# A hybrid SSD and conformer layer on eight cores: recurrent states of both directions side by side, and another order of the work inside a scan step

## The chip, the cores and the metric

The kernel runs on the 8 NeuronCores of one Trainium2 chip. Every core works on its own two context sequences of 256 tokens and one latent sequence of 1024 tokens, 1536 tokens in all, with the same program and no exchange between cores. The metric is the device time in microseconds of the slowest core, as a median over runs.

A core has five engines with a queue of instructions each, which meet only at semaphores: PE (matmul, writes the 8 PSUM banks of 128 x 512 f32), DVE (vector), ACT (activation functions), POOL (GpSimd) and SP (here it only issues DMAs). An instruction that waits holds up everything behind it in its own queue.

## The reference, cut to what matters

Two layers. The change lies in layer 0, in its Mamba-2 mixer, which has 4 groups of 4 heads of 64 channels, and a state of 128 per channel. Per direction (forward `f`, backward `b`) and chunk of 128 tokens:

```python
acs = cumsum(dt * a_neg)                       # inside a chunk
y_diag = einsum(cb, lmat, xdt)                 # lmat = exp(acs_i - acs_j)
chunk_states = einsum(bm, exp(acs_end - acs), xdt)
def step(h, inp):                              # chunk_decay = exp(acs_end)
    dec, st = inp
    return h * dec[..., None, None] + st, h
h_final, h_in = lax.scan(step, h0, (chunk_decay, chunk_states))
y_off = einsum(cm, exp(acs), h_in)             # the carried part
y = y_diag + y_off                             # then + D * x, * silu(z), grouped RMS norm
```

Context sequences start from zero states and their last states are outputs; the latent sequence starts from given states. Before the scan, x, B and C pass a depthwise convolution of width 4. Layer 0 has a second branch, a conformer convolution, and then an output projection with a layer norm; layer 1 is a gated MLP with position mixing.

## The kernel before

The 1536 tokens of a core are 12 chunks of 128 (0 and 1, 2 and 3: the context sequences; 4 to 11: the latent one). Setup, the conformer branch and tables of exponents come first. Then comes one loop, `for n in range(-13, 51)`, that every engine's function walks with its own share of the work, and that does two things at once: chunk n of the scan (48 chunks: 4 groups times 12), and the **fill** of the next group (its projections, convolution, transposes into token order, gates, and its states). I call n mod 12 the **step**; group `a = n // 12 + 1` is filled while group `a - 1` is scanned. Twelve steps are a **cycle**. Group 0 is filled with no scan beside it, group 3 is scanned with no fill beside it (the tail). After the loop come the output projection of layer 0 and layer 1.

What a step holds, by the lines of the profile:

- `chunk_front`: in steps 0, 4 and 8 the matmul C*B (L525) of a block of four chunks, which DVE masks (L1177); in every step two matmuls of exponents (L531), which ACT turns into exponentials (L806) and DVE multiplies into the matrices MT (L1184).
- `chunk_carried`: the matmuls E (L540) and off (L546, states times C), ACT's exponential of E (L813), and DVE's product of both (L1203), which frees PSUM bank 6 for the next off.
- `chunk_y`: the matmuls of the chunk before (L557, L563), which need MT and xdt (POOL, L1438).
- Per block of four chunks: `block_y` on DVE (L1210), `block_gate` on POOL (L1452), the squares on ACT (L831), a matmul that sums them (L571), `block_rstd` on ACT (L839, L841), `block_out` on DVE (L1218), and a store of SP.
- Fill: `raw` (L470, tiles of eight 512-column matmuls, read by ACT L776 or L779), `conv4` (L481, L484, read by ACT L790 with Silu), `tokens` (L495, read by DVE L1143), `gate_z` (L503, read by ACT L798 with Silu). They share the two PSUM banks 0 and 1 with E, as a ring: a tile waits until the tile two turns before it has been read.
- States: position k of 12 in a group's scan order stands for one chunk per direction. POOL weights x (`end_weights`, L1431), PE makes both directions' contribution in bank 7 (L514), ACT copies the state so far to bf16 for the off matmuls (L822), DVE multiplies it with the decay in place (L1153) and adds the contribution (L1164). All of that is done per direction, so 2 ACT copies, 2 products and 2 sums for a k. `states_at(n)` puts k = 0 in step 9, 1 in step 10, 2 and 3 in step 11, and two each in steps 0 to 3. The two states of a step stand directly behind each other in every queue.

The order in a step is written out by hand and is the order of each queue. On PE it is: front, fill, carried, y, sum of squares, third tokens tile, states, gate tiles, and in step 11 the next group's first raw tile. On ACT: front, fill's reads, carried, states, squares, rstd, gates. On DVE: front, tokens, carried, block_y, third tokens, states, block_out.

## Time and profile before

Median of three runs: 1376.35 us (1375.05 to 1468.91).

| | value |
|---|---|
| profiled execution, its time | 1382.68 us |
| its span (first to last instruction, slowest core) | 1380.8 us |
| spans of the eight cores | 1367.9 to 1380.8 us |
| mean granted TensorE clock, by core | 0.875 to 0.882 |
| PE, DVE, ACT, POOL busy | 74%, 51%, 34%, 36% |
| first exponent matmul of chunk 0 | 426.7 us |
| first exponent matmul of chunk 36 | 802.6 us |
| last `block_out` ends | 881.4 us |

The profile is of the slowest core. Busy shares are averages over stages with different limits, so the scan has to be read on its own: it runs from 426.7 to 881.4 us, a third of the span.

### The profile page before, as it was taken

The page shows a single profiled execution, that of the slowest core. Times are in us where ns is not written, and L with a number is a line of the kernel's source. Part 1 is how long each engine was busy: PE and PEld are TensorE (multiplying, and loading weights), DVE is VectorE, ACT ScalarE, POOL GpSimd, SP SyncE. Part 2 cuts the span into 40 slices and gives each one's busy share as a digit, 9 for nine tenths or more (in the row PEclk, how much of TensorE's full clock was granted, in tenths as well). Part 3 has the DMA queues.
Part 4 walks back from the last instruction along what each step waited for, and adds up shares of the span by engine and source line. Part 5 has one row for each costly group of instructions (what it writes and reads, how often), then busy time and mean ns, then how long its engine had stood idle before and what let it go on. Part 6 is the DMA issues. An engine that isn't in the chain of part 4 may idle for free.

```text
span 1380.8 us, 18801 instructions; the slowest of 8 cores (1367.9 to 1380.8 us)
## 1 busy us (share of the span) xinstructions
PE 1016.4 (74%) x5715; PEld 490.9 (36%) x5715; DVE 705.9 (51%) x1071; ACT 468.8 (34%) x798; POOL 503.2 (36%) x450
## 2 busy tenths in 40 slices
PE   0476888965367666667667746478888899999995
PEld 0233445542123332223223312133444444444442
DVE  4134366431555445733653396254555655555675
ACT  2112223221464455436554644213333411111222
POOL 1006754742574136413731454233223200000376
PEclk9888899988688788779978955599999999999998
DMA  9936666687551101201010134483221973441143
GB/s 178 224 91 127 128 126 138 143 162 186 122 136 40 35 12 22 53 12 25 26 39 17 33 75 119 95 223 124 92 92 10 249 123 47 51 54 19 49 150 122
DMA packets 102958, 130.17 MB, mean 94 GB/s; under 512 B 42088, under 2 KB 85608, under 8 KB 98768
## 3 DMA queue, kind: packets, MB, share of 16 engines
q0 software_dynamic: 36032, 48.21, 23.1%
q1 hardware_dynamic: 66832, 80.78, 18.7%
q8 instruction: 50, 0.82, 0.2%
q14 instruction: 44, 0.36, 0.1%
HBM read 141.79 MB, written 35.38 MB: 128 GB/s over the span
## 4 chain that ended last, share of the span: by engine, by line
PE 51%; issue 12%; DVE 11%; DMA 9%; ACT 8%; POOL 6%; SPq 2%; DVEq 0%; POOLq 0%; ACTq 0%
PE ps L682 12%; PE ps L629 12%; PE ps L470 5%; PE ps L379 5%; DMA arena<-wbr 4%; PE ps L649 3%; POOL arena L1352 3%; PE ps L503 2%; DMA arena<-ada 2%; DMA arena<-ltD 2%; PE ps L531 1%; PE ps L403 1%; PE ps L484 1%; ACT arena L806 1%; ACT arena L813 1%
## 5 line engine op out<-in xcount | busy, mean ns | idle before, releaser
L629 PE MATMUL ps<-arena 128*128 128x512 bf16 x768 | 173.3, 385 | 19.4 <-DMA arena<-ltD 18.4
L682 PE MATMUL ps<-arena 128*128 128x512 bf16 x768 | 173.5, 378 | 3.5 <-DVE arena L1310 3.5
L379 PE MATMUL ps<-arena 128*128 128x512 bf16 x576 | 136.9, 395 | 24.5 <-DMA arena<-wbr 16.4
L1510 POOL TENSOR_TENSOR arena<-arena 128x1024 f32<-128x1024 f32 x24 | 56.8, 2367 | 194.9 <-ACT arena L903 194.9
L629 PEld LDWEIGHTS ps<-arena 128*128 128x128 bf16 x768 | 75.9, 99 | 115.4 <-issue 26.4
L470 PE MATMUL ps<-arena 128*128 128x512 bf16 x384 | 114.0, 461 | 4.0 <-DVE arena L1110 2.8
L1061 DVE SCALAR_TENSOR_TENSOR arena<-arena,ps 128x256 bf16<-128x256 f32 (+1 forms) x32 | 57.3, 1883 | 109.8 <-ACT arena L732 103.4
L1184 DVE SCALAR_TENSOR_TENSOR arena<-arena 128x512 bf16<-128x512 f32 x96 | 69.0, 759 | 85.7 <-ACT arena L806 83.4
L682 PEld LDWEIGHTS ps<-arena 128*128 128x128 bf16 x768 | 72.5, 97 | 83.5 <-issue 3.6
L649 PE MATMUL ps<-arena 128*128 128x512 bf16 x384 | 88.5, 383 | 17.0 <-ACT arena L918 17.0
L1445 POOL TENSOR_TENSOR arena<-arena 128x512 f32<-128x512 f32 x24 | 31.1, 1296 | 177.8 <-DVE arena L1203 165.6
L379 PEld LDWEIGHTS ps<-arena 128*128 128x128 bf16 x576 | 57.0, 101 | 99.0 <-issue 40.1
L1203 DVE TENSOR_TENSOR arena<-ps,arena 128x512 f32<-128x512 f32 x48 | 33.0, 688 | 104.5 <-ACT arena L813 62.1
L1352 POOL TENSOR_TENSOR arena<-arena 128x640 bf16<-128x640 f32 x64 | 84.4, 1369 | 0.0
L939 ACT ACTIVATE arena<-ps 128x512 f32<-128x512 f32 x48 | 28.8, 600 | 143.4 <-PE ps L682 143.4
L1318 DVE TENSOR_TENSOR arena<-ps,arena 128x512 f32<-128x512 f32 x48 | 33.3, 694 | 69.7 <-PE ps L682 63.3
L470 PEld LDWEIGHTS ps<-arena 128*128 128x128 bf16 x384 | 42.5, 115 | 71.3 <-issue 46.3
L1153 DVE TENSOR_TENSOR arena<-arena 128x256 f32<-128x256 f32 x72 | 64.4, 935 | 4.5 <-ACT arena L822 4.5
L1250 DVE TENSOR_TENSOR arena<-ps,arena 128x512 f32<-128x512 f32 x48 | 33.3, 693 | 65.0 <-PE ps L629 39.6
L1345 POOL DMA_DIRECT2D arena<-wug x16 | 14.1, 882 | 141.6 <-PE ps L673 121.3
L1431 POOL TENSOR_TENSOR arena<-arena 128x256 bf16<-128x256 bf16 x88 | 60.6, 714 | 13.0 <-PE ps L514 13.0
L514 PE MATMUL ps<-arena 128*128 128x256 bf16 x88 | 20.0, 316 | 61.1 <-DVE arena L1164 44.2
(190 smaller groups left out, 1790.4 us busy)
## 6 DMA issues: line engine op xcount, KB each, us to landing
arena<-ada POOLq DMA_DIRECT2D x12, 1024.0 KB, 10.9
arena<-xin SPq DMA_DIRECT2D x16, 512.0 KB, 14.0
arena<-wout POOLq DMA_DIRECT2D x8, 1024.0 KB, 12.5
arena<-wug POOLq DMA_DIRECT2D x16, 512.0 KB, 5.7
cD<-arena SPq DMA_DIRECT2D x8, 784.0 KB, 5.7
arena<-cD SPq DMA_DIRECT2D x8, 784.0 KB, 5.4
arena<-wbr POOLq DMA_DIRECT2D x8, 768.0 KB, 14.5
arena<-ltD SPq DMA_DIRECT2D x12, 512.0 KB, 4.3
```

What stands on the lines that cost most here:

```text
L379: m = e.matmul(b, w[:, k, j * 128:(j + 1) * 128], hT[:, k, tb * 512:(tb + 1) * 512], start=(k == 0), stop=(k == 7))
L470: m = e.matmul(b, S1[:, k, jt * 128:(jt + 1) * 128], hT[:, k, tb * 512:(tb + 1) * 512], start=(k == 0), stop=(k == 7))
L629: m = e.matmul(b, V[:, c, kt, :] if L_ else ltt[c % 3][:, kt, :], w[:, k, :], start=(kt == 0), stop=(kt == 15))
L649: m = e.matmul(b, hT[:, k, c * 128:(c + 1) * 128], wv[vb][:, k, :], start=(k == 0), stop=(k == 7))
L682: m = e.matmul(b, w[:, k, (1 - j) * 128:(2 - j) * 128], hT[:, k, tb * 512:(tb + 1) * 512], start=(k == 0), stop=(k == 7))
L1061: a = e.scalar_tensor_tensor(u[:, :, o:o + w // 8].rearrange("p q j -> p j q"), bA2[i % 2][:, so:so + w].rearrange("p (j q) -> p j q", q=8 ...
L1153: e.tensor_tensor(v464(hs[d][s]), v464(hs[d][s]), Etab[:, c, 1, hsl].unsqueeze(2).broadcast_to([128, 4, 64]), ALU.mult).then_inc(*up("dve_ ...
L1184: e.scalar_tensor_tensor(MT[d][i % 2], L[di].rearrange("p (r i) -> p r i", r=4), 1.0, CBm[d][:, q * 128:(q + 1) * 128].unsqueeze(1).broadc ...
L1250: e.tensor_tensor(otmp[nh], ps[bank_of[("out", L_, c, nh)]], gate_b[:, r, sl], ALU.mult).then_inc(*up("dve_out", "read", ("out", L_, c, nh)))
L1352: e.tensor_tensor(T2[ct % 2][:, g, :].rearrange("p (w c) -> p w c", c=16), wtab[:, ct * 8 + g, :].unsqueeze(2).broadcast_to([128, 40, 16]) ...
L1431: t = e.tensor_tensor(v464(xdd[k % 2][:, i, :]), v464(sets[g % 2]["x_tok"][:, o[k][1], :]), bc_p(wdd[:, o[k][1], hsl]), ALU.mult)
L1510: e.tensor_tensor(xt[c % 3], xh[c % 3], lnp["lng"], ALU.mult).then_inc(*up("pool_ln", "lnout_g", L_, c))
```

## The change

1. **States side by side.** One tile holds the states of both directions. One ACT copy (`hand_on`), one DVE product and one DVE sum of 512 elements replace two each of 256. The product goes from one tile to another (`state_at`), so it no longer waits for the copy of the same k, but for the copy that last read its target. The decays are laid out in that order once, in the tables (`Tdec`, 22 small DVE copies), in the place of `dtA`.
2. **Kept once.** The bf16 states `h_in` have one buffer for all groups and not two. So the copies of k = 1 and k = 4 wait for the off matmuls of the group before.
3. **Other steps for the states.** Two each in steps 9, 10, 11, 0 and 1, and one in step 2. The first stands directly behind the front, the second behind the fill. ACT's copies have a table of their own (`copies_at`): those of k = 4 to 7 come in step 0, behind the fill's reads.
4. **Tokens in whole banks.** Eight transposes fill a bank, then four, with one DVE copy each: two tiles for three.
5. **Order in a step.** Carried part and y come directly behind the front, and the fill behind them. DVE's carried part of chunk n moves to the start of step n + 1. The blocks' chain moves later: block_y and the gate to the step after, the squares to step 2, 6 and 10, their sum and rstd to steps 3, 7 and 11, block_out and the store to steps 0, 4 and 8. The sum of squares is now the first thing on PE in its step. The loop ends at 52.

```diff
+        diagA = A.bf(16 * 128)...
+        hs = [A.f32(512).rearrange("p (d x) -> p d x", d=2) for _ in range(4)]
...
+        h_in = A.bf(2 * NT * 256).rearrange("p (d k x) -> p d k x", d=2, k=NT)
...
+        Tdec = dtA.rearrange("p c (g x) -> p c g x", g=4)
...
-        rst = t2
+        rst = A.f32(512)
...
+        state_at = lambda k: hs[{0: 0, 1: 1, 2: 0, 3: 2}.get(k, k % 2)]
         def states_at(n):
             a, st = n // 12 + 1, n % 12
+            if 0 <= a < 4 and 9 <= st:
+                return [(a, k) for k in (2 * (st - 9), 2 * (st - 9) + 1)]
+            if 1 <= a <= 4 and st < 3:
+                return [(a - 1, k) for k in (6 + 2 * st, 7 + 2 * st) if k < NT - 1]
+        def copies_at(n):
+            a, st = n // 12 + 1, n % 12
+            if 0 <= a < 4 and 9 <= st < 11:
+                return [(a, 2 * (st - 9) + 1)]
+            if 1 <= a <= 4 and st < 3:
+                return [(a - 1, k) for k in ((4, 5, 6, 7), (8, 9), (10, 11))[st]]
...  PE
             for n in range(-13, 52):
+                if n >= 7 and n % 4 == 3:
+                    block_squares((n - 7) // 12, (n - 7) % 12 // 4)
                 if 0 <= n < 48:
                     chunk_front(n)
+                for g, k in states_at(n)[0:1]:
+                    state(g, k)
+                if 0 <= n < 48:
+                    chunk_carried(n)
+                if 1 <= n <= 48:
+                    chunk_y(n - 1)
                 if 0 <= a < 4:
                     if st == 0:
                         raw(a, 0, 1)
...
                 if 0 <= a < 4 and st == 8:
                     tokens(a, 2)
+                for g, k in states_at(n)[1:2]:
                     state(g, k)
...  ACT
+            def hand_on(g, k):
+                if g and k == 1:
+                    e.wait_ge(*of("off", g - 1, 3))
+                elif g and k == 4:
+                    e.wait_ge(*of("off", g - 1, 11))
+                e.wait_ge(*(of("h0", g) if k == 4 else of("h", g, k - 1)))
+                e.activation(h_in[:, :, k, :], hs[3] if k == 4 else state_at(k - 1), AF.Copy)...
...  (order: front, rstd, carried, fill's reads, copies, squares, gates)
...  DVE, in the tables
+                for i, d in enumerate("fb"):
+                    for k in range(NT - 1):
+                        t = e.tensor_copy(Tdec[:, k, :, 4 * i:4 * i + 4], Etab[:, chunk_at(d, k), 1, 16 * i:16 * i + 16]...)
...  DVE, state(g, k)
+                H = state_at(k)
...
+                    e.wait_ge(*of("h", g, k - 1))
...
+                    if k in (4, 6, 7, 8, 9, 10):
+                        e.wait_ge(*of("h_in", g, 3 if k == 4 else k - 1))
+                    e.tensor_tensor(H..., (hs[3] if k == 4 else state_at(k - 1))..., Tdec[:, k, g, :]..., ALU.mult)...
+                    e.wait_ge(*of("S", g, k))
+                    e.wait_ge(*of("dec", g, k))
+                    e.tensor_tensor(H..., H..., ps[7], ALU.add)...
...  DVE, the loop
+                if 1 <= n <= 48:
+                    chunk_carried(n - 1)
+                if n >= 5 and n % 4 == 1:
+                    block_y((n - 5) // 12, (n - 5) % 12 // 4)
+                if n >= 8 and n % 4 == 0:
+                    block_out((n - 8) // 12, (n - 8) % 12 // 4)
                 if 0 <= n < 48:
                     chunk_front(n)
+                for g, k in states_at(n)[0:1]:
+                    state(g, k)
```

**PE, from the end of step 11 over step 0 into step 1.** L514 and, after the change, L529 are state contributions; L470 and L486 raw tiles; L525 and L540 C*B; L531 and L546 exponents; L540, L546 and then L555, L561 the carried part; L563 and L578 y. Before:

```order
L514 MATMUL ps<-arena 128x256 x4
L470 MATMUL ps<-arena 128x512 x8
L525 MATMUL ps<-arena 128x128 x4
L531 MATMUL ps<-arena 128x512 x2
L470 MATMUL ps<-arena 128x512 x16
L540 MATMUL ps<-arena 128x128 x4
L546 MATMUL ps<-arena 128x128 x4
L563 MATMUL ps<-arena 64x128 x8
L514 MATMUL ps<-arena 128x256 x4
L531 MATMUL ps<-arena 128x512 x2
```

Now:

```order
L529 MATMUL ps<-arena 128x256 x2
L486 MATMUL ps<-arena 128x512 x8
L540 MATMUL ps<-arena 128x128 x4
L546 MATMUL ps<-arena 128x512 x2
L529 MATMUL ps<-arena 128x256 x2
L555 MATMUL ps<-arena 128x128 x4
L561 MATMUL ps<-arena 128x128 x4
L578 MATMUL ps<-arena 64x128 x8
L486 MATMUL ps<-arena 128x512 x16
L529 MATMUL ps<-arena 128x256 x2
L546 MATMUL ps<-arena 128x512 x2
L529 MATMUL ps<-arena 128x256 x2
```

The pair of states of a step (four matmuls in a row) is taken apart: one stands behind the exponents, one behind the raw tiles.

**ACT, steps 4 and 5 of a cycle.** L806 and L823 are the exponentials of the front, L776, L779 and L793, L796 the reads of raw tiles, L813 and L830 the exponential of E, L831 the squares. Before:

```order
L806 ACTIVATE arena<-ps 128x512 x2
L776 ACTIVATE arena<-ps 128x2x256
L779 ACTIVATE arena<-ps 128x512
L813 ACTIVATE arena<-ps 128x512
L831 ACTIVATE arena<-arena 128x512 x2
L806 ACTIVATE arena<-ps 128x512 x2
```

Now:

```order
L823 ACTIVATE arena<-ps 128x512 x2
L830 ACTIVATE arena<-ps 128x512
L793 ACTIVATE arena<-ps 128x2x256
L796 ACTIVATE arena<-ps 128x512
L823 ACTIVATE arena<-ps 128x512 x2
L830 ACTIVATE arena<-ps 128x512
```

The squares no longer stand ahead of step 5's exponentials.

**ACT, steps 2 and 3.** L838 are the copies of states, L846 the squares, L854 and L856 rstd, L807 the convolution's reads (before: L822, L831, L839, L841, L790). Before:

```order
L806 ACTIVATE arena<-ps 128x512 x2
L779 ACTIVATE arena<-ps 128x512
L813 ACTIVATE arena<-ps 128x512
L822 ACTIVATE arena<-arena 128x256 x4
L806 ACTIVATE arena<-ps 128x512 x2
L790 ACTIVATE arena<-ps,arena 128x512 x6
L813 ACTIVATE arena<-ps 128x512
```

Now:

```order
L823 ACTIVATE arena<-ps 128x512 x2
L830 ACTIVATE arena<-ps 128x512
L796 ACTIVATE arena<-ps 128x512
L838 ACTIVATE arena<-arena 128x2x256 x2
L846 ACTIVATE arena<-arena 128x512 x2
L823 ACTIVATE arena<-ps 128x512 x2
L854 ACTIVATE arena<-ps,arena 128x512
L856 ACTIVATE arena<-arena 128x512
L830 ACTIVATE arena<-ps 128x512
L807 ACTIVATE arena<-ps,arena 128x512 x6
```

The squares stand behind the copies at the end of step 2, and rstd comes between step 3's exponentials and its carried part.

## Rows read from the trace of the kernel before

**Rows 1.** Chain that ended last (page, part 4): share of the span by engine.
```profile
PE 51%; issue 12%; DVE 11%; DMA 9%; ACT 8%; POOL 6%; SPq 2%; DVEq 0%; POOLq 0%; ACTq 0%
```

**Rows 2.** Busy time by stretch: stretch, length, PE, PEld, DVE, ACT, POOL (instructions), clock, DMA.
```profile
551.40:583.20 31.80, 20.44 (x112) 8.37 (x112) 23.06 (x35) 14.35 (x31) 14.62 (x18) 0.81 0.24 51
583.20:598.80 15.60, 10.21 (x58) 4.70 (x58) 6.61 (x12) 9.65 (x15) 2.49 (x2) 0.72 0.07 17
598.80:623.00 24.20, 16.04 (x98) 7.63 (x98) 8.33 (x16) 6.70 (x12) 3.49 (x3) 0.73 0.05 14
623.00:637.80 14.80, 12.81 (x89) 6.17 (x88) 4.92 (x8) 10.88 (x17) 3.31 (x3) 1.00 0.08 19
637.80:651.70 13.90, 7.63 (x49) 3.55 (x48) 7.29 (x11) 5.33 (x8) 7.87 (x8) 0.75 0.33 42
651.70:677.80 26.10, 17.22 (x111) 7.77 (x110) 13.90 (x23) 17.19 (x28) 18.15 (x20) 0.93 0.05 12
551.40:677.80 126.40, 84.35 (x507) 38.19 (x506) 64.11 (x103) 64.09 (x109) 49.92 (x54) 0.82 0.13 27
426.70:802.60 375.90, 251.17 (x1501) 113.56 (x1500) 186.92 (x305) 191.25 (x321) 140.88 (x158) 0.83 0.13 27
802.60:881.50 78.90, 44.03 (x261) 18.58 (x260) 55.63 (x86) 34.03 (x68) 38.39 (x40) 0.50 0.36 85
```

**Rows 3.** PE's waits in one cycle, 551.4 to 677.8 us: total, times, longest.
```profile
PE ps L495 <- DVE arena L1143: 12.8, 3, 6.6
PE ps L514 <- DVE arena L1164: 11.4, 3, 5.5
PE ps L525 <- DVE arena L1164: 4.8, 1, 4.8
```

**Rows 4.** Timeline, steps 4 and 5 of that cycle: start, length, instruction, idle before.
```profile
610.43 2.49 POOL L1452 TENSOR_TENSOR arena<-arena 128x512 f32<-128x512 f32 x2 [12.08 <-DVE arena L1210]
...
613.01 0.63 ACT L831 ACTIVATE arena<-arena 128x512 bf16<-128x512 f32 x1 [0.59 <-POOL arena L1452]
613.54 1.07 ACT L806 ACTIVATE arena<-ps 128x512 f32<-128x512 f32 x2
...
616.07 0.58 PE L495 MATMUL ps<-arena 128*128 128x128 bf16 x4 [6.61 <-DVE arena L1143]
```

**Rows 5.** Timeline, the second state of step 0.
```profile
562.15 0.58 PE L514 MATMUL ps<-arena 128*128 128x256 bf16 x2 [5.48 <-DVE arena L1164]
```

**Rows 6.** Groups of instructions, 400 to 950 us: count, busy, mean ns, idle before.
```profile
L1184 DVE SCALAR_TENSOR_TENSOR arena<-arena 128x512 bf16<-128x512 f32 x96 | 69.0, 759 | 85.7 <-ACT arena L806 83.4 <-DVE arena L1177 1.5 <-PE ps L540 0.5
...
L806 ACT ACTIVATE arena<-ps 128x512 f32<-128x512 f32 x96 | 52.2, 594 | 15.9 <-PE ps L531 13.7 <-DVE arena L1184 2.0
...
L1203 DVE TENSOR_TENSOR arena<-ps,arena 128x512 f32<-128x512 f32 x48 | 33.0, 688 | 104.5 <-ACT arena L813 62.1 <-PE ps L563 31.3 <-PE ps L531 11.0
...
L1164 DVE TENSOR_TENSOR arena<-arena,ps 128x256 f32<-128x256 f32 x72 | 26.8, 411 | 0.0
...
L806 ACT ACT_TABLE_LOAD x10 | 12.8, 1283 | 0.5 <-PE ps L531 0.3
```

**Rows 7.** Single lines (shortest, median, longest ns), and two rows of the timeline at the tables.
```profile
L1153 DVE TENSOR_TENSOR arena<-arena x72: 408/806/2989, 418.9 to 832.0; 128x256 f32<-128x256 f32 x72
...
L980 DVE TENSOR_TENSOR arena<-arena x8: 689/691/886, 80.3 to 108.6; 128x512 f32<-128x512 f32 x8
...
165.15 1.31 DVE L1006 TENSOR_SCALAR arena<-arena 128x32 f32<-128x32 f32 x1
...
242.18 0.17 DVE L993 TENSOR_TENSOR arena<-ps,arena 128x8 f32<-128x8 f32 x1 [1.34 <-PE ps L347]
```

**Rows 8.** Raw and gate tiles: groups in the cycle, and two tiles in the timeline.
```profile
L470 PE MATMUL ps<-arena 128*128 128x512 bf16 x96 | 29.2, 467 | 0.2 <-ACT arena L839 0.2
L503 PE MATMUL ps<-arena 128*128 128x512 bf16 x48 | 12.5, 414 | 2.6 <-ACT arena L839 1.4 <-ACT arena L813 1.2
...
574.80 3.43 PE L470 MATMUL ps<-arena 128*128 128x512 bf16 x8
...
625.66 1.89 PE L470 MATMUL ps<-arena 128*128 128x512 bf16 x8 [0.25 <-ACT arena L839]
```

More of the change, by code:

```diff
@@ L253, in build_nc @@
         dtS = [A.bf(NT * 32) for _ in range(3)]
-        dtR = A.f32(NT * 32)
+        dtR = acsT.rearrange("p c h -> p (c h)")
         SUMS = ("tle", "tge", "tgt", "ones", "tlt")
@@ L813, in chunk_carried @@
                 e.activation(Esb[n % 2], ps[bank_of[("E", g, i)]], AF.Exp).then_inc(*up("act_scan", "read", ("E", g, i)))
-            def state(g, k):
-                if k == 0 and g >= 2:
-                    e.wait_ge(*of("off", g - 2, 11))
-                for i, (d, o) in enumerate((("f", order2), ("b", order1))):
-                    s, c, first, last = o[k]
-                    if not (first and s < 2):
-                        e.wait_ge(*(of("h0", g, d) if first else of("h", g, d, k - 1)))
-                        e.activation(h_in[g % 2][d][:, c, :], hs[d][s], AF.Copy).then_inc(*up("act_scan", "h_in_" + d, g, k))
-                        C.at[("h_in", g, k)] = C.at[("h_in_" + d, g, k)]
+            def hand_on(g, k):
[4 more added lines that the diff above has]
+                e.wait_ge(*(of("h0", g) if k == 4 else of("h", g, k - 1)))
+                e.activation(h_in[:, :, k, :], hs[3] if k == 4 else state_at(k - 1), AF.Copy).then_inc(*up("act_scan", "h_in", g, k))
             def block_squares(g, blk):
@@ L846, in scalar @@
             e.activation(stat[:, 0, :], stat[:, 0, :], AF.Exp, scale=-0.5).then_inc(*up("act_branch", "brstd"))
-            for n in range(-13, 51):
+            for n in range(-13, 52):
                 a, st = n // 12 + 1, n % 12
@@ L850, in scalar @@
                     chunk_front(n)
+                if n >= 7 and n % 4 == 3:
+                    block_rstd((n - 7) // 12, (n - 7) % 12 // 4)
+                if 0 <= n < 48:
+                    chunk_carried(n)
                 if 0 <= a < 4:
@@ L1455, in gpsimd @@
             e.wait_ge(*of("sums", 31))
-            first_columns(0)
+            first_columns()
             diagonal_d(0)
-            for n in range(-12, 51):
+            for n in range(-12, 52):
                 a, st = n // 12 + 1, n % 12
@@ L1502, in gpsimd @@
                 e.dma_start(out=wv[vb], in_=kn(wv_d[vb], 8)).then_inc(*up("d_wv%d" % vb, "wv", vb, by=16))
+            for p in range(2):
+                e.wait_ge(*of("ya", 3, 2, p))
             e.dma_start(out=wsTb, in_=wsT_d.rearrange("p (g i) -> p g i", g=16)).then_inc(*up("d_wsT", "wsTb", by=16))
@@ L1603, in final_state @@
                 for d in "fb":
-                    e.wait_ge(*of("h", g, d, 2 * s + 1))
-                    e.dma_start(out=ho_d[d][s, g], in_=hs[d][s]).then_inc(*up("d_ho%s%d" % (d, s), "stored", g, d, s, by=16))
-            for n in range(-12, 51):
+                    e.wait_ge(*of("h", g, 2 * s + 1))
+                    e.dma_start(out=ho_d[d][s, g], in_=state_at(2 * s + 1)[:, "fb".index(d), :]).then_inc(*up("d_ho%s%d" % (d, s), "stored", g, d, s, by=16))
+            for n in range(-12, 52):
                 a, st = n // 12 + 1, n % 12
```

192 lines of the change are left out of this document (85 added, 107 removed).

## The prediction

> **What bounds the kernel now.** I read the chain of waits first: half of what ended last is PE, and no other engine has more than 11% [rows 1]. But the change touches only the scan, so I went on to the busy times by stretch. The three cycles in which a group is scanned and the next one filled take 375.9 us, 125.3 each; the tail takes 78.9. In the cycle that I took apart (126.4 us) PE works 84.4 and stands idle 42, DVE and ACT are each busy 64, POOL 50 [rows 2]. No engine is full there: PE waits, in the order of its own queue, for chains that run over the other engines. The list of PE's waits names two: tokens tiles that wait for DVE's copy, 12.8 us, and states that wait for the sum before, 11.4 and 4.8 [rows 3]. The reader should also see the granted clock: it is 1.00 in the stretch with few waits and 0.72 to 0.75 behind the long ones [rows 2], which are the two levels of 2.4 and 1.2 GHz mixed. A tile of eight matmuls takes 1.89 at one level and 3.43 at the other [rows 8].
>
> **PE's work without the clock's losses.** The 18 raw and gate tiles of the cycle took 29.2 and 12.5 us; at 1.89 each they are 34.0, so 7.7 less. With about 1 us for the convolution, 84.4 becomes 75.6. The change removes and adds no matmul. So I count each stretch after as work at the high level plus waits, with 0.2 us for each hand-over between engines (my estimate, from the 0.1 between POOL's and ACT's rows in [rows 4]).
>
> **Steps 4 and 5 (24.2 us before).** In step 5 the third tokens tile waits 6.6 us. [Rows 4] show why: ACT does the squares before step 5's exponentials, the squares wait for POOL's gate of 2.5, and DVE's copies stand behind MT, which needs the exponentials. Afterwards squares are not in this place. In step 4 a table load (1.28, [rows 6]) now precedes the exponentials, since Silu ran last: 1.28, then 1.2 for the exponentials (L806), 1.4 for MT (L1184 at its shorter lengths) and about 0.7 for the copy (L1203's length is the nearest) put the first raw tile 2.4 later than PE's own work. Step 5 waits 0.55. Work 13.1, waits 2.9: 16.0, a gain of 8.2.
>
> **Step 8 (13.9).** The same chain: work 6.45, waits 2.4, 8.9; a gain of 5.0.
>
> **Steps 0 to 2 (31.8).** Before, a second state waits for copy, product and sum of the first: 5.5 us in step 0 [rows 5]. Now one sum of 512 costs 0.69 (L1203) for 2 x 0.41 (L1164), and one product at least 0.69 (L980), where two took 0.8 at the least and 1.6 in the median [rows 6, 7]; I take 1.3, because POOL works beside it, between 0.69 and 1.87 (twice the 0.935 that the group's 64.4 us over 72 come to). In step 0 the first state waits for DVE's masks (2.1). The second is no longer behind the first alone: the product of k = 6 must wait for the copies of k = 4 and 5, and these stand on ACT behind the read of the second raw tile. That makes 0.2 + 0.6 + 1.2 + 1.3 + 0.7, less the overlap, 3.75 of waiting at the end of the step. Step 1 waits 1.05, and step 2, where k = 9 has the same dependence, 2.65. Waits 9.5, work 17.2: 26.7, a gain of 5.1.
>
> **Step 3 (15.6).** The cb matmul's wait of 4.8 goes. New: the sum of squares is first on PE, and ACT does the squares behind the last state copy: 2.8. Then rstd stands before the carried part on ACT, and the first two convolution tiles need its banks: 2.5 more. Work 7.9, waits 5.3: 13.2, a gain of 2.4.
>
> **Steps 6 and 7 (14.8).** Here the change costs. The squares follow the read of the last raw tile in step 6, so PE waits 2.3 at the head of step 7, and rstd delays the convolution by 2.5. Work 13.2, waits 4.8: 18.0, a loss of 3.2.
>
> **Steps 9 to 11 (26.1).** States 1, 3 and 5 each wait for DVE, whose MT stands behind ACT's table load and exponentials: 2.5, 3.0 and 4.4 with the bank of the sum of squares. Work 17.7, waits 9.9: 27.6, a loss of 1.5.
>
> **Sum of a cycle.** 110.5 at the high level, with waits of 35 in place of 42. For the clock I add 6 of the 8.7 that it costs now: the wait of 6.6 is gone, but waits of 2.5 to 4 remain before raw tiles in five steps. The step from 9 to 11 shows both: waits up to 3.8 with a clock of 0.93 [rows 2]. So 116.5, or 26.4 us less in three cycles. **Tail**: no fill covers anything; fewer hand-overs in steps 0 to 2 and two steps more at the end, which are short without a scan chunk: 4 less, between 0 and 10. **Lead-in** of group 0: k = 4 and 5 now come in front of chunk 0 with no scan beside them, two times product, sum and hand-over: 3 more (0 to 5). **Tables**: 22 small copies on DVE, at 0.17 (L993) 3.7 us; next to POOL's work a 128x32 operation took 1.31 [rows 7], which makes 28.8. DVE is half idle over the span and can catch up, and POOL runs out of its own work when DVE's results stay away, so I take 2 on the path, nearer to 3.7 than to 28.8, between 0 and 10; the rest is rival 4. SP's queue gets its stores later and before its 16 row loads, POOL's sums stand one step later; both have more than a step of slack, so nothing, and up to 1 us a cycle if the slack is gone.
>
> Together -26.4 - 4 + 3 + 2 = -25.4. Against the profiled execution: 1382.7 to 1357. It lies 6.3 above the median of the runs, so the forecast is **1351** (-1.8%). A measurement of this kernel tells about 2%, 27.5 us, from no change.
>
> The Trainium skill has a rule that speaks against the tables: in "GPSIMD Engine Reference", section 1, Specifications, the SBUF interface of GpSimd is shared with VectorE, and instructions in a two-port mode, as "VectorE: DVE Perf Modes" (Mode 2x_2P) allows an f32 copy from SBUF to SBUF, contend with it. The 1.31 of L1006 and the span from 408 to 2989 ns of L1153 agree. By it the 22 copies would cost up to 28.8; it is rival 4.
>
> **Rivals.**
> 1. *The clock recovers.* With no wait above 4.4 the engine could stay at 2.4 GHz through the cycle. For it: 0.93 and 1.00 in the stretches with short waits. Against: 0.81 in steps 0 to 2, where waits remain. Then a cycle is 110.5: -44.4 - 4 + 5 gives 1333.
> 2. *The new waits are longer.* In six places of a cycle PE now waits for ACT work behind a fill (squares twice, state copies twice, rstd twice). One more microsecond in each makes a cycle 122.5: -8.4 - 4 + 5 gives 1369. For it: L1184 and L1153 take up to three times their shortest when POOL is active. Against: DVE has idle time in all these steps.
> 3. *The clock stays down, and it is slower.* Waits of 2 to 4 us are now in nine of twelve steps, ahead of or between the tiles. If every raw, gate and convolution tile ran at 1.2 GHz, 18 x 1.54 and about 10 for the convolution would be 38 per cycle. It decides from 24 of these 38 on: 134.5 a cycle is 27.6 above now in three. At two thirds (25) a cycle is 135.8: +31.5 - 4 + 5 gives 1409. For it: 0.72 and 0.73 in the middle steps, the tail at 0.50. Against: total idle time falls by a sixth.
> 4. *The decay copies collide with POOL* on the path: 1351 - 2 + 28.8 = 1378. Against: 0.17 for an operation of this size where nothing blocked it, and POOL's own dependence on DVE there.
>
> **How the numbers follow.** My sum 42%, rival 1 20%, rival 2 22%, rival 3 10%, rival 4 6%. Faster by over 2% (below 1348.8): all of rival 1 and some 18 points of my own case, whose bounds reach 12 us to either side: 38%. Slower by over 2%: rival 3, 10%. Within 2%: 52%. The range goes from 1325 (rival 1 with the tail's better bound) to 1382 (rival 4 and its spread), and leaves out rival 3 and some 5% at each end.
>
> **What the next profile would show.** Right: a cycle of 113 to 120 us between first exponent matmuls of two groups; no wait of the tokens tile above 3; step 5 near 7 us; the sum of squares waiting 2 to 3 us for ACT in steps 3 and 7; the second state of step 0 waiting some 4 for DVE; ACT's copies 36 or more of 0.6. Wrong: a clock of 0.9 and more in the cycles (rival 1) or under 0.75 (rival 3); decay copies of over 1 us at the tables (rival 4); waits of over 6 at the squares (rival 2).

## The result: 0.5% faster, where 1.8% was forecast

The changed kernel takes 1375.6 us in the median (1368.6 to 1477.9, 20 runs); the kernel before, on the same chips, 1382.6 (1375.1 to 1468.9, 20 runs). The ratio is 0.9948, 95% interval 0.9929 to 0.9967: a gain of some 7 us, where 25 were forecast. It lies within 2% and in the range, but the size is off by most of its amount. In some executions of every kernel (here those above 1440 us) the cores of one die run at a lower granted clock; the ratios leave these out.

The page of the changed kernel (core 6): span, busy times, granted clock in 40 slices, and the chain that ended last, by engine.

```profile
span 1372.3 us, 18462 instructions; the slowest of 8 cores (1364.2 to 1372.3 us)
PE 1008.9 (74%) x5620; PEld 493.4 (36%) x5715; DVE 717.4 (52%) x1001; ACT 463.1 (34%) x758; POOL 519.6 (38%) x444
PEclk9888999988589997788788755599999999999998
PE 50%; DVE 15%; DMA 13%; issue 9%; ACT 7%; POOL 4%; SPq 1%; DVEq 1%; POOLq 0%; ACTq 0%
```

DVE's share of the chain rose from 11% to 15% [rows 1]. The same stretches as in [rows 2], in the changed kernel's second cycle: steps 0 to 2, 3, 4 and 5, 6 and 7, 8, 9 to 11, the cycle, and the tail.

```profile
550.10:580.70 30.60, 19.90 (x107) 8.46 (x108) 20.88 (x24) 13.55 (x25) 12.15 (x13) 0.83 0.28 50
580.70:591.00 10.30, 8.67 (x55) 4.78 (x56) 4.31 (x5) 7.49 (x12) 2.68 (x2) 0.83 0.11 28
591.00:607.50 16.50, 13.52 (x93) 6.44 (x95) 8.13 (x14) 6.71 (x11) 6.33 (x5) 0.90 0.02 4
607.50:625.30 17.80, 14.37 (x90) 7.08 (x90) 7.05 (x8) 11.73 (x20) 4.98 (x4) 0.90 0.34 45
625.30:634.50 9.20, 5.84 (x48) 3.03 (x48) 6.15 (x9) 5.06 (x7) 6.22 (x7) 1.00 0.03 6
634.50:669.50 35.00, 21.79 (x113) 9.46 (x114) 17.27 (x21) 17.99 (x27) 21.76 (x24) 0.76 0.06 19
550.10:669.50 119.40, 84.09 (x498) 39.26 (x506) 63.80 (x81) 62.52 (x99) 54.11 (x54) 0.84 0.15 28
788.90:869.50 80.60, 40.88 (x253) 18.61 (x256) 63.70 (x70) 33.74 (x60) 41.87 (x35) 0.50 0.40 80
```

Against [rows 2] the middle steps became short (16.5 for 24.2, 9.2 for 13.9), and steps 9 to 11 long (35.0 for 26.1), at a clock of 0.76 for 0.93: between the two levels of 2.4 and 1.2 GHz, nearer the lower than before. PE's longest waits of that stretch, and the place of one of them in the timeline:

```profile
PE ps L529 <- DVE arena L1178: 7.7, 2, 4.1
PE ps L529 <- DVE arena L1191: 4.7, 1, 4.7
```

```profile
635.00 0.39 PE L529 MATMUL ps<-arena 128*128 128x256 bf16 x2
...
636.64 1.09 ACT L823 ACTIVATE arena<-ps 128x512 f32<-128x512 f32 x2
637.41 2.59 DVE L1210 SCALAR_TENSOR_TENSOR arena<-arena 128x512 bf16<-128x512 f32 x2 [4.51 <-ACT arena L823]
...
639.92 0.68 DVE L1178 COPY arena<-ps 128x512 f32<-128x512 f32 x1
...
640.75 0.58 PE L529 MATMUL ps<-arena 128*128 128x256 bf16 x2 [4.12 <-DVE arena L1178]
641.13 4.47 PE L519 MATMUL ps<-arena 128*128 128x512 bf16 x10
```

The state's contribution (L529) is in PSUM at 635.4. DVE is idle, but its next instruction is MT (L1210), which needs ACT's exponentials; the copy (L1178) stands behind and ends at 640.6. PE has little else to do meanwhile, and the gate tiles (L519) then begin slower: ten of their matmuls take 4.47 us, where eight take 1.89 at the high level [rows 8].

The lead-in, the cycles and the tail, as means of the eight cores (the slowest core is another one in the two executions). "Branch" is the start of the last matmul of the branch's convolutions, "chunk 0" and "chunk 36" are the first exponent matmuls of these chunks, the cycles lie between them, and "tail" is from chunk 36 to the start of the last `block_out`. The names in the first column stand at the experiments below.

| kernel | ratio to before (95%) | branch | chunk 0 | chunk 36 | three cycles | tail |
|---|---|---|---|---|---|---|
| before | | 310.2 | 421.3 | 795.1 | 373.8 | 78.0 |
| after | 0.9948 (0.9929, 0.9967) | 315.3 | 432.4 | 786.6 | 354.2 | 79.3 |
| b_copies22 | 1.0076 (1.0048, 1.0104) | 315.6 | 426.7 | 802.2 | 375.5 | 77.8 |
| a_copies12 | 0.9951 (0.9925, 0.9977) | 313.1 | 428.3 | 785.4 | 357.0 | 79.4 |
| a_tables_late | 0.9916 (0.9886, 0.9946) | 315.5 | 428.5 | 782.4 | 354.0 | 79.2 |
| b_banks | 1.0056 (1.0036, 1.0076) | 310.9 | 422.5 | 802.8 | 380.2 | 77.8 |
| a_state_first | 0.9756 (0.9715, 0.9798) | 315.9 | 430.9 | 756.0 | 325.1 | 79.2 |
| a_states_old | 0.9714 (0.9690, 0.9738) | 317.7 | 433.0 | 753.5 | 320.6 | 80.3 |
| a_copies_early | 0.9855 (0.9832, 0.9879) | 316.3 | 431.3 | 774.1 | 342.8 | 79.1 |
| a_order_back | 1.0196 (1.0165, 1.0227) | 316.6 | 433.9 | 823.9 | 390.1 | 73.6 |
| a_tail_old | 0.9968 (0.9948, 0.9989) | 315.5 | 432.0 | 787.2 | 355.2 | 81.5 |
| a_combo2 | 0.9580 (0.9546, 0.9614) | 311.8 | 425.8 | 735.2 | 309.5 | 77.5 |
| a_combo3 | 0.9439 (0.9414, 0.9463) | 310.7 | 424.6 | 720.5 | 295.9 | 76.7 |
| a_combo3_old | 0.9489 (0.9464, 0.9514) | 310.1 | 424.0 | 722.6 | 298.6 | 77.7 |

So the change gains 19.6 in the cycles, and loses 11.1 ahead of them, 1.3 in the tail and 1.2 behind it: 6.0 on the mean of the cores.

### The profile page after: what moved, and what is told of

It is laid out like the page before. It is cut to its first block, busy times and chain, and to the rows that moved or that the text cites. A ratio compares the mean times of both kernels' runs of the same rounds, so it can differ in the third digit from the quotient of the medians.

```text
span 1372.3 us, 18462 instructions; the slowest of 8 cores (1364.2 to 1372.3 us)
## 1 busy us (share of the span) xinstructions
PE 1008.9 (74%) x5620; PEld 493.4 (36%) x5715; DVE 717.4 (52%) x1001; ACT 463.1 (34%) x758; POOL 519.6 (38%) x444
## 4 chain that ended last, share of the span: by engine, by line
PE 50%; DVE 15%; DMA 13%; issue 9%; ACT 7%; POOL 4%; SPq 1%; DVEq 1%; POOLq 0%; ACTq 0%
PE ps L646 11%; PE ps L699 11%; PE ps L395 6%; PE ps L486 4%; DMA arena<-wbr 4%; PE ps L519 4%; DMA arena<-ada 3%; PE ps L666 3%; DVE arena L1210 3%; DMA arena<-ltD 2%; POOL arena L1379 2%; PE ps L500 2%; DVE arena L1187 2%; PE ps L546 2%; ACT arena L823 1%
## 5 line engine op out<-in xcount | busy, mean ns | idle before, releaser
L646 PE MATMUL ps<-arena 128*128 128x512 bf16 x752 | 173.7, 387 | 20.7 <-DMA arena<-ltD 19.8
L699 PE MATMUL ps<-arena 128*128 128x512 bf16 x749 | 173.9, 383 | 4.5 <-DVE arena L1337 3.5
L1210 DVE SCALAR_TENSOR_TENSOR arena<-arena 128x512 bf16<-128x512 f32 x96 | 95.3, 1033 | 120.2 <-ACT arena L823 110.6
L395 PE MATMUL ps<-arena 128*128 128x512 bf16 x561 | 134.3, 394 | 29.9 <-DMA arena<-wbr 15.5
L646 PEld LDWEIGHTS ps<-arena 128*128 128x128 bf16 x768 | 76.2, 100 | 117.0 <-issue 29.0
L486 PE MATMUL ps<-arena 128*128 128x512 bf16 x370 | 100.3, 425 | 16.2 <-DVE arena L1164 7.4
L1462 POOL TENSOR_TENSOR arena<-arena 128x512 bf16<-128x512 bf16 x48 | 56.9, 1185 | 137.3 <-PE ps L578 137.1
L699 PEld LDWEIGHTS ps<-arena 128*128 128x128 bf16 x768 | 73.2, 98 | 85.7 <-issue 7.5
L666 PE MATMUL ps<-arena 128*128 128x512 bf16 x375 | 87.2, 382 | 17.8 <-ACT arena L933 17.3
L395 PEld LDWEIGHTS ps<-arena 128*128 128x128 bf16 x576 | 56.8, 100 | 102.3 <-issue 43.5
L1455 POOL TENSOR_TENSOR arena<-arena 128x256 bf16<-128x256 bf16 x88 | 68.2, 797 | 34.1 <-PE ps L529 34.1
L954 ACT ACTIVATE arena<-ps 128x512 f32<-128x512 f32 x48 | 28.7, 598 | 144.6 <-PE ps L699 144.6
L529 PE MATMUL ps<-arena 128*128 128x256 bf16 x88 | 19.9, 315 | 74.4 <-DVE arena L1191 42.2
L1345 DVE TENSOR_TENSOR arena<-ps,arena 128x512 f32<-128x512 f32 x48 | 33.3, 694 | 72.3 <-PE ps L699 72.3
L1277 DVE TENSOR_TENSOR arena<-ps,arena 128x512 f32<-128x512 f32 x48 | 33.3, 693 | 66.9 <-PE ps L646 57.2
L519 PE MATMUL ps<-arena 128*128 128x512 bf16 x185 | 59.3, 487 | 11.4 <-DVE arena L1164 10.8
L500 PE MATMUL ps<-arena 128*128 128x512 bf16 x120 | 34.6, 420 | 42.7 <-ACT arena L807 40.9
L823 ACT ACTIVATE arena<-ps 128x512 f32<-128x512 f32 x96 | 52.7, 596 | 36.2 <-PE ps L546 25.1
## 6 DMA issues: line engine op xcount, KB each, us to landing
arena<-wbr POOLq DMA_DIRECT2D x8, 768.0 KB, 16.2
```

Source lines behind the costliest of these rows:

```text
L395: m = e.matmul(b, w[:, k, j * 128:(j + 1) * 128], hT[:, k, tb * 512:(tb + 1) * 512], start=(k == 0), stop=(k == 7))
L486: m = e.matmul(b, S1[:, k, jt * 128:(jt + 1) * 128], hT[:, k, tb * 512:(tb + 1) * 512], start=(k == 0), stop=(k == 7))
L500: m = e.matmul(b, diagA[:, jt * 4 + k, :], rawpad[jt % 2][:, o:o + 512], start=(k == 0), stop=(k == 3))
L519: m = e.matmul(b, S2[:, k, j * 128:(j + 1) * 128], hT[:, k, tb * 512:(tb + 1) * 512], start=(k == 0), stop=(k == 7))
L646: m = e.matmul(b, V[:, c, kt, :] if L_ else ltt[c % 3][:, kt, :], w[:, k, :], start=(kt == 0), stop=(kt == 15))
L666: m = e.matmul(b, hT[:, k, c * 128:(c + 1) * 128], wv[vb][:, k, :], start=(k == 0), stop=(k == 7))
```

## The experiments

**Decay copies alone (b_copies22).** Into the kernel before:

```diff
+for i, o in enumerate((order2, order1)):
+    for k in range(NT - 1):
+        t = e.tensor_copy(Tdec[:, k, :, 4 * i:4 * i + 4], Etab[:, o[k][1], 1, 16 * i:16 * i + 16]...)
```

> The kernel before with one addition: the 22 small decay copies of the change stand on DVE behind wdd, and nothing reads them. On the mean of eight cores the changed kernel begins its first raw tile 7.2 us later (315.3 to 322.6) and chunk 0 11.1 us later (421.3 to 432.4). Theory 1: the copies hold up DVE in the conformer branch, whose convolutions stand on the path to group 0; then this kernel begins raw tiles 5 to 7 us later than the one before, and ends 4 to 8 us later (ratio 1.003 to 1.006). Theory 2: the later start is only what two executions differ by in their loads; then it ends within 1.5 us of the kernel before.

Ratio 1.0076. The branch ends 5.4 later, and chunk 0 begins 5.4 later; PE shows it as one wait (here core 5, the list of waits from 236 to 262 us):

```profile
PE ps L379 <- DVE arena L1067: 5.1, 1, 5.1
```

The kernel before has no such wait there. Theory 1 holds for the place and the 5 to 7 us; its ratio (1.003 to 1.006) was too low. The time rose by some 10 us: the cycles of this execution were 1.7 longer, and the rest is not accounted for.

**Twelve copies for 22 (a_copies12).**

```diff
+e.tensor_copy(Tdec[:, 0:NT - 1, :, 0:4], Etab[:, 0:NT - 1, 1, 0:16]...)
+for k in range(NT - 1):
+    t = e.tensor_copy(Tdec[:, k, :, 4:8], Etab[:, chunk_at("b", k), 1, 16:32]...)
```

> The changed kernel with 12 decay copies in place of 22: the forward direction, whose chunks are in order, is one copy of 128x176, the backward one stays 11 copies. The table is the same. Theory 1 (the copies are on the path): ten copies fewer of the 22 that took 8.55 us; chunk 0 begins 2 to 4 us earlier and the end comes 2 to 4 us earlier than in the changed kernel (ratio to the kernel before 0.992 for 0.995). Theory 2 (chance of loads): no difference over 1 us.

The ratio, 0.9951, is that of the changed kernel. The wait on PE fell only from 5.1 to 4.2, and the rows tell why: shortest, median and longest, in the changed kernel and in this one.

```profile
L1071 DVE COPY arena<-arena x22: 161/165/1296, 240.7 to 249.1; 128x16 f32<-128x16 f32 x22
```

```profile
L1069 DVE COPY arena<-arena x1: 332/332/332, 243.8 to 243.8; 128x176 f32<-128x176 f32 x1
L1071 DVE COPY arena<-arena x11: 164/1043/1298, 244.1 to 250.3; 128x16 f32<-128x16 f32 x11
```

The one copy of 176 columns took 0.33; the eleven of 16 columns took 7.46 (core 5), nearly as much as the 22 did (8.55, core 6). POOL works beside them on eight multiplications in a row, of 1.31 to 1.43 each, here in the changed kernel:

```profile
237.90 10.51 POOL L1379 TENSOR_TENSOR arena<-arena 128x640 bf16<-128x640 f32 x8
```

Taken one by one in the trace, the copies that run beside them alternate: one of 1.29, which ends within 0.1 us of the end of a multiplication, then one of 0.165. In the changed kernel six such pairs last until POOL's run is over at 248.4, and the other ten copies are done within 0.9 us. With twelve copies POOL's run lies at 241.0 to 251.5, and all eleven small ones fall into it: six slow ones (1.04 once, 1.29 five times) and five of 0.165. So the ten copies that were saved are as many as were cheap, and the wait on PE fell by 0.9. In both kernels the end of POOL's run, and not their number, sets when the copies are through. The saving expected did not come.

**Copies in another place (a_tables_late)**, at the end of the branch's statistics on DVE:

```diff
 def tables_wdd():
-    for i, d in enumerate("fb"):
-        ... 22 copies
 ...
 e.scalar_tensor_tensor(stat[:, 1, :], bmean, -1.0, stat[:, 0, :], ...)
+for i, d in enumerate("fb"):
+    ... 22 copies
```

> The changed kernel with its 22 decay copies moved on DVE, from behind wdd to the end of the branch's statistics, where DVE then waits 22 to 27 us for a transfer. The kernel before with the copies added ended its branch's convolutions 5.4 us later (eight-core means 310.2 and 315.6) and took 0.76% more time. Theory 1 (the copies' place in front of the branch's work is what costs): convolutions end near 310, chunk 0 begins near 427 for 432.4, the kernel is 4 to 7 us faster than the changed one (ratio to the kernel before 0.990 to 0.992). Theory 2 (the cost comes from the longer program, not from the place): no difference over 1.5 us.

```profile
L1142 DVE COPY arena<-arena x22: 166/167/170, 325.5 to 327.1; 128x16 f32<-128x16 f32 x22
```

Each takes 0.167 now, and all of them 1.8 us, since each begins 0.08 after the one before. POOL stands idle there, and the wait on PE is gone. The ratio is 0.9916, 4 us better than the changed kernel's, with intervals that overlap; chunk 0 begins 3.9 earlier. The branch's end in the table does not show it: on cores 0 to 3 it came at 314.7 to 328.2, and core 2, the last of them, had a mean clock of 0.858 for 0.877 in the kernel before. Cores 4 to 7 ended the branch at 310.7 on average, where they ended it at 309.9 in the kernel before. Theory 1 holds, with a gain at its lower end.

**Whole banks alone (b_banks)**, in the kernel before, on PE and DVE:

```diff
-for cq in range(3):
+for half, cs in enumerate((range(8), range(8, NT))):
```

> The kernel before with one part of the change: tokens in whole banks, two tiles of 8 and 4 transposes with two copies, for three of 4. States, order and tables are as before. In its three cycles the tokens tiles wait 38.1 us in 9 waits for DVE's copies. Theory 1 (the wait is for DVE's queue, where the copies stand behind MT; a bank fewer does not remove it): the waits go to 25 to 35 us, the time is 0 to 5 us shorter (ratio 0.996 to 1.000). Theory 2 (each bank is a hand-over of its own, and the third one waits since the banks are a ring of two): the waits fall below 15 us and the kernel is 15 us or more faster (ratio under 0.989).

Slower by 0.56%. PE's waits for the tokens copies did not fall (36.6 in 9 waits, for 38.1); they moved from the third tokens tile to what follows it. Neither theory gave a loss. As I read it, the raw and gate tiles behind now wait, since both banks are held until DVE is past MT:

```profile
PE ps L470 <- DVE arena L1143: 8.4, 2, 6.6
PE ps L503 <- DVE arena L1143: 3.7, 1, 3.7
```

**First state ahead of MT on DVE, in steps 9 to 11 (a_state_first).**

```diff
+for g, k in states_at(n)[0:1] if st >= 9 else ():
+    state(g, k)
 if 0 <= n < 48:
     chunk_front(n)
-for g, k in states_at(n)[0:1]:
+for g, k in states_at(n)[0:1] if st < 9 else ():
     state(g, k)
```

> The changed kernel with one edit on DVE: in steps 9 to 11 the first state's copy or sum stands ahead of the chunk's MT, where it stood behind it. In a cycle of the changed kernel the second states of these steps wait 4.1, 3.6 and 4.7 us for the first, and the first is ready on PE 0.3 us behind the exponents. Theory 1 (the queue order on DVE is what makes the wait; the prediction's term for steps 9 to 11 missed for that reason): the three waits fall to 1 to 2 each, the cycle from 119.4 to 110 to 113, the kernel 18 to 28 us faster than the changed one (ratio to the kernel before 0.975 to 0.982). Theory 2 (ACT's table load and exponentials are the bound, the waits move to the next chunk's y, which needs MT): the cycle stays within 2 us, ratio 0.993 to 0.999.

Ratio 0.9756: by the ratios 27 us less than the changed kernel. Steps 9 to 11 of the second cycle, before them steps 0 to 2, and the cycle:

```profile
529.80:564.00 34.20, 21.58 (x109) 9.39 (x110) 23.08 (x26) 13.57 (x25) 13.76 (x14) 0.80 0.24 48
619.00:639.90 20.90, 16.60 (x115) 7.79 (x114) 14.59 (x19) 17.80 (x27) 18.95 (x21) 1.00 0.08 26
529.80:639.90 110.10, 82.44 (x499) 38.98 (x506) 63.33 (x81) 62.70 (x99) 54.95 (x54) 0.86 0.15 31
```

Steps 9 to 11 went from 35.0 to 20.9 us, with about the same matmuls: PE's busy time there fell from 21.8 to 16.6, at a clock of 1.00 for 0.76, and its waits from 13 to 4. Step 0 grew by 3.4 (13.6 for 10.2), so a part of the gain is lost there again. Theory 1 holds, at its upper end.

**States in their former steps (a_states_old).**

```diff
-return [(a, k) for k in (2 * (st - 9), 2 * (st - 9) + 1)]
+return [(a, k) for k in ((0,), (1,), (2, 3))[st - 9]]
```

> The changed kernel with the states in their former steps (1, 1 and 2 of them in steps 9 to 11, then 2, 2, 2 and 1 in steps 0 to 3, for 2, 2, 2 and 2, 2, 1), their copies with them, and a wait of POOL for the last branch Silu ahead of chunk 0 that the other order made needless; all else as changed. Steps 9 to 11 take 35.0 us in the changed kernel's second cycle (27.6 forecast), steps 0 to 3 40.9 (39.9 forecast). Theory 1 (a second state in a step costs its wait of 3.6 to 4.7 in steps 9 and 10, and about the same is given back in step 3): steps 9 to 11 fall to 28 to 31, steps 0 to 3 rise by 2 to 5, the cycle is 2 to 5 shorter, the kernel 5 to 15 us faster than the changed one (ratio to the kernel before 0.984 to 0.991). Theory 2 (what was moved forward is dearer in steps 0 to 3, where copies stand behind the fill): the cycle is longer, ratio 0.997 to 1.005.

Ratio 0.9714: 32 us less than the changed kernel, twice the most that theory 1 allowed, and its direction. Steps 9 to 11 took 24.3, 25.1 and 22.9 us in the three cycles (core 6) for 35.0, 35.0 and 32.7, and steps 0 to 3 of the second cycle 42.2 for 40.9. Steps 9 and 10 have no second state now that waits for a first one behind MT. With DVE's queue as it is, moving states forward is the part of the change that cost the most of those tried; the last run of "Together" tells whether the steps themselves are to blame.

**State copies ahead of the fill's reads on ACT, in steps 0 to 2 (a_copies_early).**

```diff
+ahead = {0: 3, 1: 1, 2: 1}.get(st, 0)
+for g, k in copies_at(n)[:ahead]:
+    hand_on(g, k)
```

> The changed kernel with one edit on ACT: of the state copies of steps 0 to 2, those whose state is already there (k = 4, 5 and 6 in step 0, 8 in step 1, 10 in step 2) stand ahead of the fill's reads in place of behind them. The prediction put 3.75 us at the end of step 0 and 2.65 in step 2 on this dependence; the changed trace shows second states waiting for DVE's sum, 6.0 us in 4 waits of the stretch from step 0 to 2, the longest 3.5. Theory 1 (the copies' place behind the fill is what is waited for): the wait of 3.5 falls under 1, steps 0 to 2 from 30.7 to 25 to 28, the kernel 9 to 17 us faster than the changed one (ratio to the kernel before 0.982 to 0.988). Theory 2 (four copies of 0.6 ahead of the fill hold back its raw tiles as long as they did the states): steps 0 to 2 within 1.5 us, ratio 0.992 to 0.999.

Ratio 0.9855, 13 us less. Steps 0 to 2 of the second cycle fell from 30.6 to 26.5. The wait of 3.5 at the end of step 0 is gone; one of 2.4 stands at the end of step 1 in its place (0.6 in the changed kernel). Theory 1 holds: the dependence that the prediction named is real, and dear.

**The order of a step undone (a_order_back).**

```diff
 if 0 <= n < 48:
     chunk_front(n)
 ... first state, then the fill
+if 0 <= n < 48:
+    chunk_carried(n)
+if 1 <= n <= 48:
+    chunk_y(n - 1)
+if n >= 5 and n % 4 == 1:
+    block_squares(...)
```

> The changed kernel with the order of a step undone and all else kept (states side by side, whole banks, tables): carried part and y behind the fill again, a block's squares, sum of squares, rstd and output product in their former steps. Theory 1 (the prediction's account: steps 4, 5 and 8 gain 13 a cycle by the order, steps 3, 6 and 7 cost together about 1): the cycle is 9 to 12 us longer than the changed kernel's 119.4, the third tokens wait of 6 us in step 5 is back, and the kernel ends 25 to 35 us later than the changed one (ratio to the kernel before 1.013 to 1.020). Theory 2 (the gain comes from the states and the banks): the cycle stays within 3 us of 119.4, ratio 0.99 to 1.00.

Ratio 1.0196, at the upper end of theory 1; the cycles are 35.9 longer in all. The wait of step 5 is back, now at the raw tile behind the tokens, as there is no third tokens tile:

```profile
627.63 1.86 PE L486 MATMUL ps<-arena 128*128 128x512 bf16 x4 [6.65 <-DVE arena L1164]
```

In the second cycle (core 6) steps 4, 5 and 8 take 41.6 us for 25.7, and steps 6 and 7 take 14.0 for 17.8, as the prediction had it. So the new order is worth 12 a cycle in this kernel, more than the whole change: with it undone the remaining parts (states, banks, tables) make the cycles 16.2 longer than before, where the banks alone, in the kernel before, made 6.4. A part of the 12 belongs to both together. With the order undone the states wait for POOL's weights, 13.7 us of that cycle in 3 waits, where the kernel before had 2.1 and the changed one none. The order alone, in the kernel before, was not run.

**The former order in the last 12 steps alone (a_tail_old).** On DVE:

```diff
-if 1 <= n <= 48:
+if 1 <= n <= 36:
     chunk_carried(n - 1)
 ...
+if 36 <= n < 48:
+    chunk_carried(n)
+if n >= 40 and n % 4 == 0:
+    block_y((n - 4) // 12, (n - 4) % 12 // 4)
```

> The changed kernel with the former order of carried parts, squares, sum of squares, rstd and output product in the last 12 chunks alone, on all engines; there nothing fills the steps. The tail, from chunk 36 to the last output product, took 78.0 us before, 79.3 in the changed kernel (eight-core means) and 73.7 in the kernel whose whole order was put back. Theory 1 (in the tail the new order costs what the states gain there): the tail is 73 to 75, the cycles as in the changed kernel, the kernel 4 to 6 us faster (ratio to the kernel before 0.990 to 0.992). Theory 2 (the 73.7 came from the state in which the cycles before it leave the queues): the tail stays above 78, ratio 0.994 to 0.996.

The tail took 81.5, not 73 to 75, and the ratio, 0.9968, is the changed kernel's. Steps 1 and 2 of the tail read 5.8 and 13.6 for 10.1 and 9.1: what the early carried part gains, a state then waits for POOL, whose weights stand behind a block's gates and two DMA issues:

```profile
808.93 0.58 PE L529 MATMUL ps<-arena 128*128 128x256 bf16 x2 [7.51 <-POOL arena L1466]
```

But the edit puts back less than it says. The gates that POOL does there are those of group 2's last block, whose whole chain, from block_y to block_out, keeps the changed steps. And on ACT rstd (L856, L858) stays ahead of the carried part (L832) in steps 5 and 9, where the kernel with the whole order undone has it behind. Step 5 of both tails, this kernel first:

```profile
829.57 0.69 ACT L856 ACTIVATE arena<-ps,arena 128x512 f32<-128x512 f32 x1 [0.44 <-DVE arena L1216]
830.88 0.58 ACT L832 ACTIVATE arena<-ps 128x512 f32<-128x512 f32 x1
```

```profile
862.40 0.60 ACT L830 ACTIVATE arena<-ps 128x512 f32<-128x512 f32 x1
862.96 0.69 ACT L854 ACTIVATE arena<-ps,arena 128x512 f32<-128x512 f32 x1
```

On core 6 the tail is 7.9 us longer here than there, 4.2 of it in steps 0 to 3 and 4.0 in steps 4 to 10. With rstd behind the carried part as well, the tail of the next kernel takes 77.5, though its cycles differ too. So the run does not show that the order has no part in the tail, and neither theory is decided by it.

**Together (a_combo2, then a_combo3 and a_combo3_old).** Four edits: first state ahead of MT, tables late, the sum of squares behind y with rstd behind the carried part, and the tail as in the run before, but with rstd behind the carried part there too. What is new on PE and ACT:

```diff
-if n >= 7 and n % 4 == 3:
-    block_squares(...)     # PE; block_rstd on ACT
 ... front, first state (PE)
 chunk_carried(n)
 ... chunk_y(n - 1) (PE)
+if 7 <= n < 40 and n % 4 == 3:
+    block_squares(...)     # PE; block_rstd on ACT
```

> The changed kernel with four edits: first state ahead of MT on DVE in steps 9 to 11 (ratio 0.9756 alone); the decay copies at the end of the branch's statistics; the sum of squares behind y on PE and rstd behind the carried part on ACT in steps 3, 7 and 11 of the cycles, where they stood at the head; and in the last 12 steps the former order, which took 73.7 us from chunk 36 to the last output product in place of 79.3. Theory 1: 4 to 6 us from the tables, 4 to 6 from the tail, and from the squares' waits (12.0 in 5) and the convolution's (10.4 in 6) of three cycles 8 to 15 with the clock that they give back: 16 to 27 us less than with the first edit alone, ratio to the kernel before 0.956 to 0.964. Theory 2 (the sum of squares waits behind y as long, and the waits move on): only the first two parts, ratio 0.966 to 0.970.

Ratio 0.958 (0.9546, 0.9614), inside theory 1's range. Against the first edit alone, chunk 0 begins 5.1 earlier, the cycles are 15.6 shorter, and the tail, from which 4 to 6 had been expected, only 1.7. Two edits more, the state copies ahead of the fill, and `block_out` at the end of the step before on DVE:

```diff
-if 8 <= n <= 40 and n % 4 == 0:
-    block_out((n - 8) // 12, (n - 8) % 12 // 4)
 ...
+if 7 <= n < 40 and n % 4 == 3:
+    block_out((n - 7) // 12, (n - 7) % 12 // 4)
```

> The kernel of four edits (ratio 0.958) with two more: the early state copies of the run beside this one, and a block's output product at the end of step 3, 7 and 11 on DVE, where it stood at the head of the next step ahead of the masks (it took 2.5 us there, and the first state of step 0 waits 3.3 for the masks). Its cycle was 104 to 106, step 0 alone 15. Theory 1: step 0 falls to 9 to 11 by the copies and the product together, the kernel is 12 to 20 us faster than that of four edits: ratio 0.943 to 0.950. Theory 2 (the product then holds back the next chunk's MT, as long as it held back the masks): 5 to 10 us, ratio 0.951 to 0.955.

Ratio 0.9439: 77 us less than the kernel before, as theory 1 said, and the best of all. Its second cycle (core 6):

```profile
518.40:620.40 102.00, 77.78 (x500) 37.23 (x507) 62.03 (x81) 61.99 (x98) 54.91 (x55) 0.92 0.17 34
```

The same matmuls, 77.8 us busy at a clock of 0.92 (84.1 at 0.84 in the changed kernel), and 24 us of waits (35). And with the states in their former steps (the edit of that run above, and `{0: 1}` in place of `{0: 3, 1: 1, 2: 1}`):

> The kernel beside this one with the states in the steps of the kernel before (1, 1, 2, then 2, 2, 2, 1) and only the copy of k = 4 ahead of the fill. This placement made the changed kernel 2.3% faster by itself, when the first states of steps 9 to 11 stood behind MT. Theory 1 (the former placement was better only because fewer states had to pass through MT in DVE's queue; with the state ahead of MT that is gone): it is 3 to 12 us slower than the kernel beside this one, ratio 0.948 to 0.960. Theory 2 (the placement is better in itself, since steps 9 and 10 have few tiles to cover a second state): it is 5 us or more faster, ratio under 0.943.

Ratio 0.9489, 0.5% worse, as theory 1 said: once states are ahead of MT, two of them in each of steps 9 to 11 do no harm. Whether they gain by it isn't shown, as fewer state copies stand ahead of the fill here.

## Why the prediction missed, by its own steps

The sum was too good by 19.4 us. What failed in it: the tables' 2 us (3 too few, for a wrong reason), the cycle's waits in steps 9 to 11 and its clock (6.8 with the choice of the core), and the tail's gain of 4 (5.3). The rest is the lead-in and what lies behind the tail.

**Steps 0 to 8 of a cycle: near, by terms that offset each other.** Steps 4 and 5 forecast 16.0, measured 16.5; step 8 8.9 and 9.2; steps 6 and 7 18.0 and 17.8; steps 0 to 3 39.9 and 40.9 (taken together, since the squares' wait of step 3 lies ahead of its first exponent matmul). The marks came as described: step 5 took 7.0, no tile waited over 1.7 for a tokens copy, the squares' sum waited 3.0 and 2.0 behind the fill, the second state of step 0 waited 3.5. ACT did 40 state copies of 0.62. But the forecasts leave the clock out and the times hold it. PE worked 62.3 in these steps for 57.9 forecast, and waited 22.1 for 24.9: the waits were taken too long by about as much as the clock cost there.

**Steps 9 to 11: the term that was mis-sized in the cycle.** Forecast 27.6 with waits of 2.5, 3.0 and 4.4 (9.9); measured 35.0, with 4.1, 3.6 and 4.7 (12.4, and 13.2 with the small ones). The chain was the right one: with the first state taken out of it the waits of the stretch fell to 4. Too small was MT: 2.59 for the two in step 9, for 1.4 forecast, and 1033 ns in the mean for one against 759 before [rows 6]. And PE's 17.7 us of work, counted at the high level, took 21.8 at a clock of 0.76, where the stretch had 0.93 before.

**The clock: mis-sized, 8.5 for 6.** The cycle's waits are 119.4 less 84.1 = 35.3, forecast 35; that they match is luck, 3.3 more in steps 9 to 11 and 2.8 less elsewhere. PE's busy time is 84.1, that is 8.5 over the 75.6 at the high level, almost the 8.7 of before. The prediction took 2.7 of these back because one long wait went; it then put two of 4 us at another place, ahead of the gate tiles. On core 6 the three cycles took 352.0 (113.2, 119.4 and 119.4), 23.9 less than core 3 had before, against 26.4. On the mean of the cores the gain is 19.6: core 3's cycles were 2.1 longer than the mean before, and core 6's 2.2 shorter than the mean after. To take one core's times for the kernel's was a part of the miss.

**Tables: the step that failed.** 2 us on the path were forecast, 5.1 to 5.4 measured. The reason given for so little was that POOL "runs out of its own work when DVE's results stay away". It had eight multiplications at hand, 10.5 us without a gap, and the copies were not through before these were. The prices were also wrong: 22 times 0.17 from [rows 7] makes 3.7, where 22 copies beside an idle POOL took 1.8, and 22 times 1.31 makes 28.8, where beside POOL only every second copy was slow, 7.6 us for twelve. Rival 4's mechanism was thus the true one, at 8.55 for its 28.8. The Trainium skill's rule of the shared SBUF interface ("GPSIMD Engine Reference", section 1, Specifications) agrees: 0.167 with POOL idle, up to 1.30 with POOL busy.

**Lead-in of group 0: near.** From the first raw tile (315.3 before, 322.6 after) to chunk 0 it took 106.0 before and 109.8 after: 3.8 for a forecast of 3. Another 2.2 of the 11.1 lie between the branch's end and the first raw tile. There PE waited 1.6 before and 3.8 after on the mean of the cores; the last to come was a transfer of weights on two cores before and on three after, and work of DVE or ACT on the others. Why it came later is open.

**Tail: missed, and not settled.** 4 less was forecast; it took 1.3 more. The gain was to come from fewer hand-overs in steps 0 to 2, and it did not: steps 0 to 3 took 31.1 before and 31.0 after (core 6). States waited 12.3 for DVE's sums before and 8.1 after, but the sum of squares at the head of step 3 now waits 5.0 for ACT. With the whole order undone the tail is 73.6, so states and banks save 4.4 there and the order costs 5.7. On core 6, of 6.2 us between the changed kernel and that one, 4.0 lie in steps 0 to 3, 1.9 in steps 4 to 10, and 0.3 behind the last exponents. Which of the order's moves makes it stays open, and so does the 1.2 behind the tail.

**The sum.** -26.4 became -19.6, +5 became +11.1, -4 became +1.3, and 0 became +1.2. Together that is -6.0 for -25.4. Of the 19.4 that are missing the tables and the cycles make about half. The result (1375.6) lies between rival 2 (1369) and rival 4 (1378). Rival 4 was at work, at a third of its price. Rival 2 was not: its six places where PE waits behind the fill took 3.5 or less, about as forecast, and the longer waits stood in steps 9 to 11. Rivals 1 and 3 had no part: the clock stayed where it was, 0.84 for 0.82. One reading of the lines was off without weight in the sum: L1153 took up to seven times its shortest (2989 for 408 ns), not three.
